# Gathering the experts' rows in four blocks of 128 slots, half of them inside the first steps

## The chip, the cores and the metric

The kernel runs on one core of a Trainium2 chip. The metric is device time in microseconds, from start to end of one execution. TensorE multiplies matrices, VectorE and ScalarE work on elements, GpSimd (POOL in the rows) adds and issues some loads, SyncE (SP) issues the rest, and 16 DMA engines move the data.

## The reference

Two layers over 256 tokens of 1024 values, all float32. Layer 0 mixes tokens by differential attention, layer 1 by a Conformer convolution; each is followed by a mixture of 32 experts, in four groups of eight.

```python
def hier_moe(h, w_rg, b_rg, w_re, b_re, w_gate, w_up, w_down):
    g_prob = softmax(t @ w_rg + b_rg)
    g_p, g_idx = lax.top_k(g_prob, 1)
    e_all = einsum('nd,gde->nge', t, w_re) + b_re
    e_top, e_idx = lax.top_k(<logits of the chosen group>, 2)
    w = g_p * softmax(e_top)
    for e in range(32):
        hid = silu(t @ w_gate[e]) * (t @ w_up[e])
        y = y + combine[:, e:e + 1] * (hid @ w_down[e])

x = x + mixer(rms_norm(x)); x = x + hier_moe(rms_norm(x))
```

Each expert has a gate and an up matrix of 1024 x 512 and a down matrix of 512 x 1024: three pieces of 2 MiB, 192 pieces in the two layers.

## The kernel before

**Weights.** `ring` holds nine pieces of 2 MiB in SBUF. SyncE (`load`, L269) issues the load of piece n once piece n-9 has been used (`piece_used`). The order is attention (8 pieces), experts of layer 0 (96), convolution (6), experts of layer 1 (96).

**Routing.** After the second normalisation of a layer, TensorE turns the normalised rows (`turn_rows`, L362), `hT` receives them with the gains, and TensorE computes the logits with experts on the partitions (L613). ScalarE copies them (L990), TensorE turns them to token by expert (L618), and VectorE (`route`, from L1288) adds the bias, picks the group and the two best experts. `first_of_max` marks the first expert that has the maximum, and in `beyond` all experts after it (L1316). The sum of the two marks is `t32`; `cum` adds up the two `beyond`. From these TensorE computes, with triangular and all-one matrices, each token's place within its expert (psum bank 6, columns 0 to 63) and its slot in the list of all 512 picks sorted by expert (columns 64 to 127), and the counts (L626 to L642). VectorE packs the two slots of each token (L1340), and `select` writes 0/1 matrices, 128 slots at a time (L1346, L1350).

**Gather.** `gather(k)` multiplies the rows `h` by a selection (L651), for one of eight blocks of columns: k 0 to 7 for slots 0 to 127, k 8 to 15 for slots 128 to 511 (384 columns at a time). VectorE and ScalarE copy in turns from three psum banks into `xg` with the gains (`rows_in`, L1427 and L1019). The rows of an expert lie together in `xg`; an expert takes 64 slots from its first (`stage`, L1412, reads `begin_i`). A count over 64 takes another branch, which does not occur with these inputs.

TensorE's order around it is written out by hand: eight gathers; the gate product of expert 0 (`up`, L664); four gathers; its up product; four gathers; then 31 steps, the first 30 of them in a loop of five by six. A step is: gate product of expert e, with the turning of the hidden rows of e-1 in its middle (L674); down product of e-1 (L695); up product of e; in every second step the turned combine weights (L682) and the combination (L706) into psum banks 0 to 3. `keep_awake` issues products that nobody reads (L369). `outs`, `combT`, `selw` and `hidT` lie over `h`, so `h` is lost when the steps begin.

**Convolution.** GpSimd waits until all 16 gathers of layer 0 are done, and then loads the convolution's parameters, the 512 KB output bias `b_out` last. After the last combination VectorE adds to x and raises `x_ready`. ScalarE squares each tile (L803), VectorE normalises it (L1070), TensorE turns it (L362), then turns the parameters (L499 to L503) and starts the products of the gated unit (L538, eight times 32 passes). VectorE copies the parameters, adds the bias to x (L1213), makes `blocks` (L1216), and begins with `glu(0)` (L1223) when ScalarE's sigmoid is there; then come the taps (L1244).

## Time and profile before

| | us |
|---|---|
| median of three runs (1250.6 to 1253.29) | 1251.62 |
| the profiled execution | 1251.42 |
| its span | 1249.7 |
| TensorE busy, matmul | 1164.4 (93%) |
| VectorE busy | 299.0 (24%) |
| ScalarE busy | 268.0 (21%) |
| GpSimd busy | 48.0 (4%) |
| DMA, mean over the span | 349 GB/s |
| chain that ended last: DMA ring<-in_moe_w_up | 25% |
| chain that ended last: PE L664 | 25% |

Busy shares are averages over stages with different limits. The chain is followed back from the last instruction to what released each step. A float32 matmul is two passes in the records, so x32 is 16 matmuls.

### The profile page before, as it was taken

To read this page: it belongs to the slowest core of one execution; us is meant where nothing else is said; L and a number is where in the kernel's file an instruction comes from. 1 tells how busy PE (TensorE), PEld (TensorE's weight loads), DVE (VectorE), ACT (ScalarE), POOL (GpSimd) and SP (SyncE) were. 2 spreads that over 40 slices of the span, in tenths; PEclk is the share of its full clock that TensorE was granted. 3 is DMA by queue.
4 is the path that set the end of the run, shared out by engine and by line. 5 is a ranking of instruction groups with operands and counts; after the bars stand their busy time and mean duration, and the time that the engine had idled before them with its cause. 6 is when DMAs were issued, how large, how long until landed. Compare 5 with 4: busy or idle time off the path is not lost.

```text
span 1249.7 us, 19188 instructions
## 1 busy us (share of the span) xinstructions
PE 1164.4 (93%) x7910; PEld 652.8 (52%) x7910; DVE 299.0 (24%) x784; ACT 268.0 (21%) x625; POOL 48.0 (4%) x51
## 2 busy tenths in 40 slices
PE   6998889999999989999989999999999998998997
PEld 3445465555555444444448755655555554444443
DVE  3365351111111111111138934311111111111111
ACT  2266421111111111111134552111111111111111
POOL 0000002000000000000004800000000000000000
PEclk9998999999999999999999999999999999999999
DMA  9783115999999999999999133399999999999995
GB/s 335 263 331 146 68 68 207 414 427 428 428 428 429 428 428 428 430 428 428 428 395 390 62 135 135 135 392 426 429 428 428 428 428 428 429 428 428 428 428 212
DMA packets 54296, 436.40 MB, mean 349 GB/s; under 512 B 16241, under 2 KB 16593, under 8 KB 29681
## 3 DMA queue, kind: packets, MB, share of 16 engines
q1 hardware_dynamic: 53584, 435.15, 84.1%
q0 software_dynamic: 672, 0.71, 0.2%
q8 instruction: 27, 0.44, 0.1%
q14 instruction: 13, 0.10, 0.0%
HBM read 434.79 MB, written 1.05 MB: 349 GB/s over the span
## 4 chain that ended last, share of the span: by engine, by line
PE 68%; DMA 26%; DVE 2%; ACT 2%; issue 1%; SPq 0%; DVEq 0%; ACTq 0%
DMA ring<-in_moe_w_up 25%; PE psum L664 25%; PE psum L695 11%; PE psum L706 7%; PE psum L459 6%; PE psum L538 5%; PE psum L479 2%; PE psum L651 2%; PE psum L584 2%; PE psum L674 2%; DMA ring<-in_diff_w_in 1%; PE psum L386 1%; PE psum L613 1%; PE psum L523 1%; PE psum L408 1%
## 5 line engine op out<-in xcount | busy, mean ns | idle before, releaser
L664 PE MATMUL psum<-ring,scratch 128*64 128x256 f32 x4096 | 478.9, 382 | 35.3 <-DMA ring<-in_moe_w_gate 18.0
L664 PEld LDWEIGHTS psum<-ring,scratch 128*64 128x64 f32 x4096 | 288.2, 137 | 211.3 <-issue 66.6
L695 PE MATMUL psum<-ring,h 128*64 128x512 f32 x1024 | 231.5, 594 | 12.2 <-DMA ring<-in_moe_w_down 11.1
L1416 DVE TENSOR_TENSOR scratch<-scratch,psum 128x256 f32<-128x256 f32 x64 | 38.3, 599 | 552.8 <-ACT scratch L1002 552.8
L1013 ACT ACTIVATE h<-psum 64x512 f32<-64x512 f32 x128 | 75.6, 591 | 319.9 <-PE psum L695 318.4
L695 PEld LDWEIGHTS psum<-ring,h 128*64 128x64 f32 x1024 | 73.1, 137 | 134.7 <-issue 127.9
L706 PE MATMUL psum<-h 128*128 128x512 f32 x256 | 118.4, 605 | 2.8 <-ACT h L1013 2.8
L459 PE MATMUL psum<-ring,hT 128*128 128x512 f32 x192 | 85.0, 594 | 1.5 <-DMA ring<-in_diff_w_in 1.5
L1006 ACT ACTIVATE h<-psum 128x256 f32<-128x256 f32 x64 | 24.6, 384 | 255.4 <-PE psum L674 255.4
L706 PEld LDWEIGHTS psum<-h 128*128 128x128 f32 x256 | 46.0, 189 | 61.9 <-issue 61.9
L1002 ACT ACTIVATE scratch<-psum 128x256 f32<-128x256 f32 x64 | 24.5, 383 | 175.5 <-PE psum L664 175.5
L1422 DVE COPY h<-psum 128x256 f32<-128x256 f32 x32 | 13.5, 423 | 189.8 <-PE psum L682 189.8
L538 PE MATMUL psum<-hT,ring 128*128 128x256 f32 x256 | 57.3, 387 | 0.0
L459 PEld LDWEIGHTS psum<-ring,hT 128*128 128x128 f32 x192 | 35.4, 190 | 41.3 <-issue 41.1
L1524 POOL TENSOR_TENSOR h<-h 128x512 f32<-128x512 f32 (+1 forms) x30 | 37.1, 1237 | 464.0 <-ACT h L937 460.0
L538 PEld LDWEIGHTS psum<-hT,ring 128*128 128x128 f32 x256 | 49.6, 194 | 7.5 <-issue 0.5
L674 PEld LDWEIGHTS psum<-con,scratch 128*64 128x64 f32 x1024 | 41.6, 138 | 10.2 <-DVE scratch L1416 2.0
L1244 DVE SCALAR_TENSOR_TENSOR psum<-scratch,psum 128x256 f32<-128x256 f32 x112 | 44.6, 483 | 0.1
L674 PE MATMUL psum<-con,scratch 128*64 128x64 f32 x1024 | 41.2, 222 | 1.5 <-DVE scratch L1416 1.5
L479 PE MATMUL psum<-ring,scratch 128*128 128x512 f32 x64 | 30.9, 628 | 1.3 <-ACT scratch L856 0.8
L1412 DVE COPY scratch<-scratch 128x512 f32 x64 | 27.3, 427 | 19.0 <-issue 17.0
L651 PE MATMUL psum<-scratch,h 128*128 128x384 f32 (+1 forms) x128 | 30.4, 394 | 0.0
(196 smaller groups left out, 640.8 us busy)
## 6 DMA issues: line engine op xcount, KB each, us to landing
ring<-in_moe_w_gate SPq DMA_DIRECT2D x64, 2048.0 KB, 31.4
ring<-in_moe_w_up SPq DMA_DIRECT2D x64, 2048.0 KB, 34.2
ring<-in_moe_w_down SPq DMA_DIRECT2D x64, 2048.0 KB, 34.7
ring<-in_diff_w_in SPq DMA_DIRECT2D x6, 2048.0 KB, 20.4
ring<-in_conv_w_in SPq DMA_DIRECT2D x4, 2048.0 KB, 30.9
ring<-in_diff_w_out SPq DMA_DIRECT2D x2, 2048.0 KB, 17.8
ring<-in_conv_w_out SPq DMA_DIRECT2D x2, 2048.0 KB, 20.1
x<-in_x SPq DMA_DIRECT2D x2, 512.0 KB, 4.1
```

The source lines that it names most:

```text
L459: mm = pe.matmul(psum[:, n % 2, :], hT[:, c, (n % 2) * P:(n % 2 + 1) * P], w[:, c, :], start=(c == 0), stop=(c == KC - 1))
L479: mm = pe.matmul(psum[:, 2 * t + n, :], att["qk"][:, t, (4 * half + c) * P:(4 * half + c + 1) * P], w[:, c, n * 512:(n + 1) * 512], start= ...
L538: mm = pe.matmul(psum[:, j, gate * T:(gate + 1) * T], w[:, c, j % 4 * P:(j % 4 + 1) * P], hT[:, c, :], start=(c == 0), stop=(c == KC - 1))
L651: mm = pe.matmul(bank, h[:, t, c, :], moe["sel"][:, t, at:end], start=(t == 0), stop=(t == NT - 1))
L664: mm = pe.matmul(psum[hf * SLOTS:(hf + 1) * SLOTS, bank, col:col + 256], rows_in[:, c, :], w[:, c, hf * 256:(hf + 1) * 256], start=(c == 0 ...
L674: mm = pe.matmul(psum[at, 6, f * SLOTS:(f + 1) * SLOTS], moe["hid"][:, f, :], ident[:, at], start=True, stop=True)
L695: mm = pe.matmul(psum[hf * SLOTS:(hf + 1) * SLOTS, 5, :], moe["hidT"][:, f, :], w[:, f, hf * 512:(hf + 1) * 512], start=(f == 0), stop=(f ...
L706: mm = pe.matmul(psum[:, 2 * hf + t, :], moe["combT"][:, t * P:(t + 1) * P], moe["outs"][:, hf * 512:(hf + 1) * 512], start=False, stop=la ...
L1013: nc.scalar.activation(moe["outs"][odd * SLOTS:(odd + 1) * SLOTS, hf * 512:(hf + 1) * 512], psum[hf * SLOTS:(hf + 1) * SLOTS, 5, :], ACT.C ...
L1244: ins = V.scalar_tensor_tensor(out=dst, in0=src, scalar=weight, in1=acc, op0=ALU.mult, op1=ALU.add)
L1416: V.tensor_tensor(moe["hid"].rearrange("q c k -> q k c"), moe["silu"].rearrange("q (k c) -> q k c", c=FC), psum[:, bank, 256:512].rearrang ...
L1524: nc.gpsimd.tensor_tensor(conv["acc"][:, both, :], conv["acc"][:, both, :], conv["prod"][:, n % 3, both, :], ALU.add).then_inc(C["pool_ste ...
```

## The change

There are four blocks of 128 slots instead of 128 and 384. A fill is a block and a range of column blocks with one psum bank; fill 1 is copied by ScalarE, all others by VectorE with one instruction. Fills 0 to 2 come ahead of the gate product of expert 0, fill 3 behind it, fill 4 behind its up product, and fills 5 to 8 at the start of steps 1 to 4. The first slots of the experts are summed from counts clipped at 64 by a product over the experts, so `cum` and `beyond` are gone. Logits are computed token by expert at once. `outs`, `selw` and `hidT` move to the end of `scratch`, `combT` to the router's weights, so `h` keeps the rows. As `h` and `scratch` are then in use longer, the convolution's parameters move into `h` and must be turned before the second tile is squared, and `b_out` moves over `cv` and is loaded when x is ready.

```diff
+FILLS = ((0, 0, 4, 5), (0, 4, 6, 6), (0, 6, 8, 7), (1, 0, 4, 5), (1, 4, 8, 6), (2, 0, 4, 6), (2, 4, 8, 6),
+         (3, 0, 4, 6), (3, 4, 8, 6))
+ACT_FILL = 1
+STEP_FILL = {1: 5, 2: 6, 3: 7, 4: 8}
...
+        conv["b_out"] = conv["cv"].rearrange("q a b -> q (a b)")[:, 0:D]
+        conv["rows"] = h[:, 1, 0:4, :]
...
             def convolution():
                 keep_awake(8)
+                pe.wait_ge(conv_params_loaded, 16 * (5 + STEPS))
+                pe.wait_ge(x_ready[2], 4)
+                pe.transpose(psum[:, 2, 0:40], conv["rows"][0:40, 0, :], ident[0:40, 0:40])
...
+                mm.then_inc(C["params_turned"], 1)
                 turn_rows(2)
...
-                    if j == 4:
+                    if j == 2:
                         pe.wait_ge(C["params"], 1)
                         pe.wait_ge(C["blocks"], 1)
...
-                        mm = pe.matmul(psum[0:CHOICES, 4 + 2 * t, 0:P], router_w[:, l, c, :],
-                                       hT[:, c, t * P:(t + 1) * P], start=(c == 0), stop=(c == KC - 1))
+                        mm = pe.matmul(psum[:, 5, 64 * t:64 * t + CHOICES], hT[:, c, t * P:(t + 1) * P],
+                                       router_w[:, l, c, :], start=(c == 0), stop=(c == KC - 1))
...
+                    mm = pe.matmul(psum[0:EXPERTS, 4, 0:P], picked[:, t, :], ones, start=(t == 0), stop=(t == 1))
+                mm.then_inc(m["counted"], 1)
+                both = picked.rearrange("q t e -> q (t e)")
+                for bank, last in ((6, True), (5, False)):
+                    pe.matmul(psum[:, bank, 0:64], before, both, start=True, stop=False)
+                    mm = pe.matmul(psum[:, bank, 32:64], ones, picked[:, 0, :], start=False, stop=last)
...
+                pe.wait_ge(m["clipped"], 1)
+                pe.matmul(psum[:, 5, 0:64].rearrange("q (a b) -> q a b", a=NT), moe["clipped"][0:EXPERTS, :],
+                          first_slot.unsqueeze(1).to_broadcast([EXPERTS, NT, EXPERTS]), start=False,
+                          stop=True).then_inc(m["pos"], 1)
...
+                def gather(n):
+                    at, c0, c1, bank = fill_at(n)
+                    for c in range(c0, c1):
+                        for t in range(NT):
+                            mm = pe.matmul(psum[:, bank, (c - c0) * P:(c - c0 + 1) * P], h[:, t, c, :],
+                                           moe["sel"][:, FILLS[n][0], t, :], start=(t == 0), stop=(t == NT - 1))
                     mm.then_inc(m["gathered"], 1)
...
                     rows_in, bank = moe["xw"][:, (k + 1) % 2], both_bank(k + 1)
+                    if isinstance(i, int) and e in STEP_FILL:
+                        pe.wait_ge(m["xg_dve"], STEP_FILL[e] - 1)
+                        pe.wait_ge(m["sel"], FILLS[STEP_FILL[e]][0] + 1)
+                        gather(STEP_FILL[e])
                     pe.wait_ge(m["xw"], e)
-                    up(at, lap, rows_in, bank, 0, lambda: turn_hidden(e - 1))
+                    up(at, lap, rows_in, bank, 0, {KC // 2: lambda: turn_after_fill(i, e)})
...
+                def turn_after_fill(i, e):
+                    if isinstance(i, int) and e in STEP_FILL:
+                        pe.wait_ge(m["xg_dve"], STEP_FILL[e])
+                    turn_hidden(e - 1)
...
-                for k in range(KC):
-                    gather(k)
+                for n in range(3):
+                    gather(n)
...
-                up(base, 0, first_in, both_bank(0), 0)
+                up(base, 0, first_in, both_bank(0), 0, {0: lambda: pe.wait_ge(m["xg_dve"], 1),
+                                                        4: lambda: pe.wait_ge(m["xg_act"], 1),
+                                                        6: lambda: pe.wait_ge(m["xg_dve"], 2)})
                 pe.wait_ge(m["sel"], 2)
-                for k in range(KC, KC + 4):
-                    gather(k)
+                gather(3)
                 up(base + 1, 0, first_in, both_bank(0), 256)
-                for k in range(KC + 4, 2 * KC):
-                    gather(k)
-                with pe.Fori(0, 5) as i:
+                gather(4)
+                for k in range(6):
+                    step(0, k)
+                with pe.Fori(1, 5) as i:
...
                         act.wait_ge(x_ready[ph], 2 * (t + 1))
+                        if ph == 2 and t == 1:
+                            act.wait_ge(C["params_turned"], 1)
...
-                for t in range(NT):
-                    act.wait_ge(m["logits"], t + 1)
-                    nc.scalar.activation(logits_T[:, t * P:(t + 1) * P], psum[0:CHOICES, 4 + 2 * t, 0:P],
-                                         ACT.Copy).then_inc(m["logits_out"], 1)
...
                 dve.wait_ge(C["params"], 1)
+                dve.wait_ge(conv_bias_loaded, 16)
...
-                    V.tensor_tensor(beyond, rev32, wide(st["first"], 2, [P, NT, EXPERTS]), ALU.is_lt)
...
+                dve.wait_ge(m["counted"], 1)
+                V.tensor_scalar(moe["clipped"][0:EXPERTS, :], psum[0:EXPERTS, 4, 0:P], float(SLOTS), None,
+                                ALU.min).then_inc(m["clipped"], 1)
...
+                more()
                 rows_in(0)
                 count()
                 rows_in(2)
+                dve.wait_ge(m["xg_act"], 1)
+                dve.wait_ge(m["xg_dve"], 2)
+                stage(1, 1)
                 select_more(1)
+                weights()
+                rows_in(3)
+                late()
+                select_more(2)
+                select_more(3)
+                hidden(0, both_bank(0))
                 rows_in(4)
+                dve.wait_ge(m["xg_dve"], 4)
+                stage(2, 0)
...
             def convolution():
+                pool.wait_ge(x_ready[2], 4)
+                pool.dma_start(conv["b_out"], p["conv_b_out"][0].partition_broadcast(P)).then_inc(conv_bias_loaded, 16)
...
-            pool.wait_ge(M[0]["gathered"], 2 * KC)
+            pool.wait_ge(M[0]["gathered"], len(FILLS))
```

## Rows read from the trace of the kernel before

**Rows 1.** Stretches: length, busy of PE, PEld, DVE, ACT, POOL, clock, DMA share, GB/s.

```profile
204.50:211.50 7.00, 4.77 (x52) 3.05 (x52) 0.85 (x2) 0.96 (x2) 5.95 (x11) 1.00 0.27 108
...
211.60:629.80 418.20, 396.59 (x3047) 211.00 (x3043) 49.31 (x107) 58.46 (x120) 3.18 (x5) 1.00 1.00 425
...
780.00:782.00 2.00, 2.00 (x6) 1.57 (x5) 1.27 (x8) 0.00 (x0) 0.00 (x0) 0.53 0.00 0
```

**Rows 2.** SyncE in order of time: the third, ninth, and layer 1's third issue.

```profile
211.61 0.33 SPq L269 DMA_DIRECT2D ring<-in_moe_w_gate  x1
...
237.52 0.33 SPq L269 DMA_DIRECT2D ring<-in_moe_w_gate  x1
...
813.33 0.33 SPq L269 DMA_DIRECT2D ring<-in_moe_w_gate  x1
```

**Rows 3.** Routing of layer 0 in order of time: start, us, instruction, idle before.

```profile
168.42 3.69 PE L613 MATMUL psum<-hT,router_w 128*36 128x128 f32 x32
...
172.14 0.27 ACT L990 ACTIVATE scratch<-psum 36x128 f32<-36x128 f32 x1 [1.48 <-PE psum L613]
...
172.82 0.23 DVE L1288 TENSOR_TENSOR scratch<-psum,router_b 128x72 f32<-128x72 f32 x1 [3.42 <-PE psum L618]
...
175.57 0.22 DVE L1316 TENSOR_TENSOR scratch<-con,stat 128x64 f32<-128x64 f32 x1
175.72 0.22 DVE L1317 TENSOR_TENSOR scratch<-con,stat 128x64 f32<-128x64 f32 x1
...
177.86 0.41 PE L626 MATMUL psum<-scratch,con 128*128 128x32 f32 x2 [0.64 <-DVE scratch L1322]
...
181.16 0.48 DVE L1346 TENSOR_SCALAR scratch<-con,stat 128x128 f32<-128x128 f32 x2
```

**Rows 4.** Gather and first products, in order of time, both layers.

```profile
168.16 0.69 DVE L1078 TENSOR_TENSOR hT<-psum,norm_gain 128x512 f32<-128x512 f32 x1 [0.82 <-PE psum L362]
...
182.39 4.02 PE L651 MATMUL psum<-scratch,h 128*128 128x128 f32 x32
...
187.04 3.67 PE L664 MATMUL psum<-ring,scratch 128*64 128x256 f32 x32 [0.64 <-ACT scratch L1019]
...
190.64 5.43 PE L651 MATMUL psum<-scratch,h 128*128 128x384 f32 x16
...
207.27 1.95 PE L664 MATMUL psum<-ring,scratch 128*64 128x256 f32 x16 [2.23 <-DVE scratch L1412]
...
782.03 4.68 PE L651 MATMUL psum<-scratch,h 128*128 128x128 f32 x32
```

**Rows 5.** Start of the convolution, in order of time.

```profile
644.35 3.62 PE L369 MATMUL psum<-con 128*128 128x256 f32 x16
...
646.21 1.06 ACT L803 ACTIVATE h<-x 128x1024 f32<-128x1024 f32 x1 [4.00 <-DVE stat L1487]
...
647.59 1.04 ACT L803 ACTIVATE h<-x 128x1024 f32<-128x1024 f32 x1
...
653.26 0.22 PE L499 MATMUL psum<-con,scratch 40*128 40x40 f32 x1 [1.34 <-DVE hT L1078]
...
654.06 18.22 PE L538 MATMUL psum<-hT,ring 128*128 128x256 f32 x76
...
654.72 2.36 DVE L1213 TENSOR_TENSOR x<-x,scratch 128x1024 f32<-128x1024 f32 x2
...
657.12 2.29 DVE L1216 TENSOR_TENSOR scratch<-con,psum 128x2048 f32<-128x2048 f32 x1
...
663.33 0.48 DVE L1223 SCALAR_TENSOR_TENSOR scratch<-psum,scratch 128x256 f32<-128x256 f32 x1 [3.93 <-ACT scratch L917]
```

**Rows 6.** Loads: KB each, us from issue to landing; last, all loads of the ring.

```profile
scratch<-in_conv_b_out POOLq DMA_DIRECT2D x1, 512.0 KB, 18.4
...
scratch<-in_conv_dw_w POOLq DMA_DIRECT2D x1, 3.0 KB, 7.4
...
DMA to landing us min/median/max: 7.5/32.2/41.4
```

More of the change, by code:

```diff
@@ L47 @@
 MEAN_BANK, VAR_BANK = 1, 4
-SCRATCH = 8320
-BEYOND = 8320 - 4 * P - D - 6168
+SCRATCH = 8384
 RING = 9
@@ L638, in experts @@
-                mm.then_inc(m["pos"], 1)
-                for at, counted in ((0, picked), (32, cum)):
-                    pe.matmul(psum[:, 4, at:at + 32], ones, counted[:, 0, :], start=True, stop=False)
-                    mm = pe.matmul(psum[:, 4, at:at + 32], ones, counted[:, 1, :], start=False, stop=True)
-                mm.then_inc(m["pos"], 1)
-                def gather(k):
-                    c, at, end, bank = gathered(k)
-                    if k >= 3:
-                        pe.wait_ge(m["xg_act" if k % 2 == 0 else "xg_dve"], (k - 3) // 2 + 1)
-                    for t in range(NT):
-                        mm = pe.matmul(bank, h[:, t, c, :], moe["sel"][:, t, at:end], start=(t == 0),
-                                       stop=(t == NT - 1))
+                picked = moe["t32"]
@@ new lines, in experts @@
+                first_slot = before[0:EXPERTS, 0:EXPERTS]
+                pe.wait_ge(m["clipped"], 1)
[3 more added lines that the diff above has]
+                for t in range(NT):
+                    pe.matmul(psum[:, 4, 0:EXPERTS], ones, picked[:, t, :], start=(t == 0), stop=(t == 1))
@@ new lines, in experts @@
+                pe.matmul(psum[:, 4, EXPERTS:2 * EXPERTS], moe["clipped"][0:EXPERTS, :], first_slot, start=True,
+                          stop=True).then_inc(m["pos"], 1)
+                def gather(n):
+                    at, c0, c1, bank = fill_at(n)
+                    for c in range(c0, c1):
+                        for t in range(NT):
+                            mm = pe.matmul(psum[:, bank, (c - c0) * P:(c - c0 + 1) * P], h[:, t, c, :],
+                                           moe["sel"][:, FILLS[n][0], t, :], start=(t == 0), stop=(t == NT - 1))
@@ L660, in up @@
                     for c in range(KC):
-                        if c == KC // 2 and between:
-                            between()
+                        if c in between:
+                            between[c]()
                         for hf in range(2):
@@ L1308, in route, with first_of_max @@
                 rev32 = wide(rev, 1, [P, NT, EXPERTS])
-                def first_of_max(mx, chosen, beyond):
+                def first_of_max(mx, chosen):
                     link(V.tensor_reduce(mx, ml, AX, ALU.max))
@@ L1315, in first_of_max @@
                     link(V.tensor_reduce(st["first"], chosen, AX, ALU.max))
-                    V.tensor_tensor(beyond, rev32, wide(st["first"], 2, [P, NT, EXPERTS]), ALU.is_lt)
                     link(V.tensor_tensor(chosen, rev32, wide(st["first"], 2, [P, NT, EXPERTS]), ALU.is_equal))
-                first_of_max(st["m1"], one, moe["cum"])
+                first_of_max(st["m1"], one)
                 link(V.scalar_tensor_tensor(out=ml, in0=one, scalar=-3 * BIG, in1=ml, op0=ALU.mult, op1=ALU.add))
-                first_of_max(st["m2"], two, moe["late"])
+                first_of_max(st["m2"], two)
@@ L1385, in late @@
                 def late():
-                    link(V.tensor_scalar(two, posm, float(SLOTS), None, ALU.is_ge))
+                    link(V.tensor_scalar(two, ml, float(SLOTS), None, ALU.is_gt))
                     link(V.tensor_tensor(moe["late"], two, comb, ALU.mult))
-                return positions, select_more, count, weights, late
+                return more, select_more, count, weights, late
             def experts(l):
@@ L1395, in experts @@
                 V.memset(moe["xg"][:, :, PICKS:], 0.0)
-                positions, select_more, count, weights, late = route(l)
+                more, select_more, count, weights, late = route(l)
                 def select_weighted(pair, at):
@@ L1421, in combine_in, with rows_in, step @@
                     dve.wait_ge(m["comb_turned"], pair + 1)
[L1422 to L1430 removed]
+                    V.tensor_copy(moe["combT"][l], psum[:, bank, 256:512]).then_inc(m["combT"], 1)
+                def rows_in(n):
+                    at, c0, c1, bank = fill_at(n)
+                    dve.wait_ge(m["gathered"], n + 1)
+                    V.tensor_tensor(moe["xg"][:, c0:c1, at],
+                                    psum[:, bank, 0:(c1 - c0) * P].rearrange("q (a b) -> q a b", a=c1 - c0),
+                                    wide(norm_gain[:, 2 * l + 1, c0:c1], 2, [P, c1 - c0, P]), ALU.mult).then_inc(
+                        m["xg_dve"], 1)
+                def step(i, k):
+                    e = 6 * i + (k + 1)
+                    if isinstance(i, int) and e in STEP_FILL:
+                        rows_in(STEP_FILL[e])
+                    if k % 2 == 1:
+                        combine_in(3 * i + k // 2)
+                    hidden(e, both_bank(k + 1))
+                    if isinstance(i, int) and e in STEP_FILL:
+                        dve.wait_ge(m["xg_dve"], STEP_FILL[e])
+                    stage(6 * i + (k + 3), (k + 3) % 2)
+                    if k % 2 == 0:
+                        select_weighted(3 * i + k // 2, 6 * i + k)
+                more()
                 rows_in(0)
```

196 lines of the change are left out of this document (75 added, 121 removed).

## The prediction

> **What bounds the kernel now.** I read first the stretches that compare what TensorE did with what the DMA engines did, then SyncE's issues, then the engines' instructions in order of time around each mixture of experts, and last the same around the start of the convolution. From 211.6 to 629.8 us the 16 DMA engines are 100% busy while TensorE is not [rows 1]. This is the weight stream: SyncE loads a 2 MiB piece as soon as the piece nine places earlier is used, and the two layers' 192 pieces pass through that ring. TensorE alone needs 25.91 us for six pieces (211.61 to 237.52 [rows 2]), the stream 6 x 4.95 us = 29.7 us (84 pieces lie between the release at 211.61 and the last `up` of the stage, whose landing TensorE awaits at 629.8: 418.2 / 84 = 4.98 us, of which I take 0.03 for the small parameter loads). So from the first release after which the DMA engines never pause, the end of a layer is fixed: that release plus 84 pieces. In the seven microseconds before 211.5 they are only 27% busy [rows 1]: the ring is full and TensorE is busy with routing and gathering. What counts is when the third release comes, in step 0's gate product: 211.61 in layer 0, 813.33 in layer 1 [rows 2]. Work taken from before it is worth its full length, work put behind it costs nothing as long as no later release falls behind the 4.95 us line.
>
> **The change, part by part.** All distances are within the profiled execution, 1251.42 us; the three timed runs have their median at 1251.62, 0.2 us above it.
>
> (1) Logits token by expert. Before, ScalarE copies the second tile's logits at 172.14, TensorE turns them, and VectorE adds the bias at 172.82 [rows 3]. Afterwards VectorE reads the product at the point where ScalarE did: 0.68 us less. The 16 products now load 128 columns and pass 36 instead of the reverse. Were loading the price, each pass would cost the 0.11 us of those below with 32 columns moving; the products of now take 3.69 us for 32 passes, 0.115 each [rows 3], so nothing is gained or lost.
>
> (2) `first_of_max` loses its `beyond` comparison, twice. The next instruction starts 0.15 us behind it [rows 3]: 0.30 us less. (The 0.22 us it is busy is the upper bound.)
>
> (3) Positions. Before, from the first position matmul to the first selection: 177.86 to 181.16 = 3.30 us [rows 3], of which ten matmuls of two passes at 0.11 take 2.2 us, the hop to VectorE some 0.3 and its own product, position and reduction 0.8. Afterwards: two matmuls that count, and VectorE starts the minimum at 0.65; done and back at TensorE by 1.0, which is itself busy with the other four matmuls until 2 x 0.22 + 4 x 0.22 = 1.32; the clipped matmul and the hop 0.22 + 0.2, VectorE goes on at about 1.75; then product 0.33 and reduction 0.33 us. Selection starts at 2.4: 0.9 us less. Bounds: 0.2 less if each of the three added hops costs 0.3 unhidden, 1.3 less if VectorE finds everything ready. The sum over groups and its reciprocal move into `weights`, which has until 197 us.
>
> (4) Gather. Before, from the first gather matmul to the third release: 182.39 to 211.61 = 29.22 us in layer 0, 782.03 to 813.33 = 31.30 in layer 1 [rows 2, 4]. A 384-column matmul pass takes 5.43 / 16 = 0.339 us, so a 128-column one 0.11, and eight matmuls (a fill of four column blocks) 16 passes = 1.75 us. The new order on TensorE: fills 0 to 2, 3.5 us, then 0.1 for the wait; `up` of the gate 3.6 [rows 4]; fill 3, 1.75; `up` 3.6; fill 4, 1.75; a wait until VectorE has copied fill 4, 0.1 + 0.69 (the copy of 128x512 with gains [rows 4]) + 0.05; fill 5, 1.75; step 0's gate product with its turned hidden rows, 4.34 (207.27 to 211.61 [rows 2, 4]). Sum 21.2 us: 8.0 less in layer 0, 10.1 less in layer 1. VectorE has before fill 3, from 1.8 on, two copies (0.69 and less), the three small instructions of `count`, one staging and one selection (its first half takes 0.48 [rows 3]): some 4.2 us, an estimate; it is done at 6.0, and TensorE asks at 7.2. The second release comes early enough: it would have to be 4.95 before the third and is 8.7 before.
>
> (5) Three fills sit behind the third release, in steps 2, 3 and 4, 1.75 us each. Up to the release at 237.52 there are two: 25.91 + 3.5 = 29.4 us against 29.7 on the line. Covered, with 0.3 us to spare there and more later. Were the cover gone, each excess microsecond is one of the total.
>
> (6) Outputs, combined weights and hidden rows move to other SBUF addresses: the same instructions, nothing. `h` stays whole until step 4; GpSimd's parameter loads start there, at about 240 instead of 205 us. They now share the saturated stream (0.19 MB, at 425 GB/s 0.45 us, small packets perhaps double), while the 0.52 MB bias (1.2 us) leaves it: 0.5 us less, between 0 and 1.
>
> (7) The parameters are turned ahead of the rows. TensorE leaves its idle products at 644.35 + 3.62 = 647.97, turns parameters for 0.8 us (653.26 to 654.06), and only then may ScalarE square the second tile, which it did at 647.59 [rows 5]: 1.3 us later. The 0.8 us behind the rows are gone: net 0.5 us more.
>
> (8) The bias load. It is now issued by GpSimd when x is ready (646.2 [rows 5] + 0.5 = 646.7), in the middle of the stream, and VectorE waits for it before bias additions and blocks, 2.36 + 2.29 us, behind which its first `glu` queues. VectorE did that from 654.72 and then stood until the `glu` at 663.33 [rows 5]. So the load costs nothing if it lands by 658.7, 12.0 us after issue; then one for one (TensorE's third product waits for the blocks as well, some 5 us later). The trace has this load at 18.4 us, but behind another one of its queue; the smallest of that queue, 3 KB, took 7.4 us as the stream started [rows 6]. I take 8 us, nearer to the small one because bytes are not what it waits for: no cost. At 18.4 us the cost is 6.4.
> The Trainium skill (DMA: Bandwidth & Descriptors, Queues, rings and completion order) says that each DMA engine takes turns between queues by whole packets of several descriptors, so a lone load waits for a few of the stream's packets and not for the pieces outstanding. The 7.4 us for 3 KB [rows 6] agrees; by that rule the bias is hidden.
>
> (9) Layer 1. The same: 0.68 + 0.30 + 0.9 + 10.1 = 12.0 us less. In 780 to 782 the granted clock is 0.53 [rows 1], between its levels of 1.2 and 2.4 GHz, while TensorE does the idle products ahead of the gather; I leave that loss in the sum. If it does not recur, the 32 passes of the gather take 4.02 instead of 4.68 us [rows 4] and begin earlier by up to the length that the six idle passes lost, some 1 us: up to 1.7 us more.
>
> Sum: layer 0 0.68 + 0.30 + 0.9 + 8.0 = 9.9; parameters 0.5; convolution +0.5; layer 1 12.0; together 21.9 us less. 1251.42 - 21.9 = 1229.5, and 0.2 to the median: **1229.7 us**.
>
> **The rivals.**
> Forecast: both releases come 10 to 12 us sooner and the stream carries it to the end. Chance 0.74; own range 1227 to 1233.
> Late bias: the load needs 12 to 20 us, as the 18.4 of [rows 6] allows; up to 6.4 us more, 1236. Against it, that row had another load ahead of it. Chance 0.10.
> Fills break the stream: if the waits around fills 5 to 8 (VectorE must copy one before TensorE turns hidden rows) cost over 0.3 us up to step 3, the DMA engines pause. With 1.5 us per fill and layer at two fills, 6 us more: 1236. For it, the small margin; against it, VectorE is 12% busy there (49.31 of 418 us [rows 1]). Chance 0.08.
> No gain, or slower: the bias waits as a piece of the ring does. The longest landing there is 41.4 us [rows 6]; then it lands at 688.1, the first `glu` comes at 692.8, 29.4 us late, and the time is 1229.7 + 29.4 = 1259. It decides from a landing of 34 us on. Against it: every load of GpSimd's queue in the same stream took 18.4 or less. Chance 0.04.
> The clock: TensorE's clock falls within the shortened stretches elsewhere than now. The loss in 780 to 784 was under 2 us; two such give 1233.5, and none gives 1227. Chance 0.04.
>
> **How the numbers follow.** Likeliest 1229.7. The low end 1226 has the clock loss gone, 1.3 for the positions in both layers and 1 for the parameters. The high end 1236.5 takes in the late bias and the broken stream. Outside remain the slow rival and mishaps together. A measurement of this kernel tells 0.2% (2.5 us) from no change. Faster holds all but the rival of no gain and its like: 0.95; same 0.02; slower 0.03.
>
> **What would show it.** The third release about 29 minus 10 us after the routing begins, and SyncE's issues after it never starving: DMA share 1.0 from some 202 us. The first release near 188. Fill 4's copy as the only wait of over 0.5 us ahead of it. The first `glu` of the convolution as far behind x_ready as now (17.1 us) plus 0.5. The bias landing in under 12 us. Wrong would make it: a landing above that, a DMA share below 0.98 in steps 1 to 4, or a low granted clock in the first products of step 0.

## The result, and the profile after

The changed kernel took 1237.78 us in the median of six runs (1233.5 to 1245.31), the kernel before 1251.57 us beside it: a ratio of 0.989 (95% interval 0.9863 to 0.9917), 13.8 us less. The forecast was 1229.7 us with 1236.5 as its upper end: the direction held, the size did not. The six times are 11.8 us apart, those of before 2.7; in later sets of 11 to 17 executions the kernel before spread over 4.9 to 7.4 us. The profiled execution of the changed kernel is its slowest: 1245.31 us, span 1243.6.

What the forecast saw as the lever is there. Three stretches of the changed kernel (columns as in [rows 1]), the first of the weight stream of layer 0, the second of layer 1, the third of the logits of layer 0:

```profile
208.80:627.20 418.40, 401.35 (x3094) 215.87 (x3090) 51.21 (x110) 58.44 (x120) 8.16 (x14) 1.00 1.00 424
806.40:1222.00 415.60, 400.27 (x3092) 215.46 (x3089) 51.22 (x110) 58.45 (x120) 0.00 (x0) 1.00 1.00 426
...
172.00:174.00 2.00, 2.00 (x11) 2.00 (x11) 0.00 (x0) 0.55 (x2) 0.00 (x0) 0.50 0.04 8
```

From the third release on the DMA engines are 100% busy in the mean of the stretch, as before. In the third row stands what was not foreseen: a granted clock of 0.50, the lower of TensorE's two levels, 1.2 instead of 2.4 GHz, in a stretch that had 1.00 before.

Routing and gather of layer 0 in order of time; the rows answer to [rows 3, 4], and SyncE's to [rows 2]:

```profile
164.12 1.04 PE L369 MATMUL psum<-con,h 128*128 128x128 f32 x8
...
169.65 6.38 PE L619 MATMUL psum<-router_w,hT 128*128 128x36 f32 x32
...
175.84 3.76 PE L604 MATMUL psum<-scratch 128*128 128x512 f32 x4
176.14 0.23 DVE L1299 TENSOR_TENSOR scratch<-psum,router_b 128x72 f32<-128x72 f32 x1 [5.42 <-PE psum L619]
...
179.39 3.27 PE L376 MATMUL psum<-con 128*128 128x256 f32 x12
...
180.78 0.15 DVE L1333 TENSOR_TENSOR stat<-stat 128x2 f32<-128x2 f32 x1
...
182.59 0.62 PE L628 MATMUL psum<-con,scratch 128*32 128x128 f32 x4
...
185.27 0.48 DVE L1359 TENSOR_SCALAR scratch<-con,stat 128x128 f32<-128x128 f32 x2
...
186.81 3.73 PE L652 MATMUL psum<-scratch,h 128*128 128x128 f32 x32
...
208.83 0.33 SPq L276 DMA_DIRECT2D ring<-in_moe_w_gate  x1
...
238.64 0.33 SPq L276 DMA_DIRECT2D ring<-in_moe_w_gate  x1
```

The 32 passes of the logits take 6.38 us instead of 3.69, so VectorE starts routing 12.0 us behind the first turned rows (164.12) and not 10.0 (172.82, 162.81 being the first turned rows before). The zeroing and idle products behind them run at the lower level too (3.76 us for 4 passes, 1.98 before), and TensorE is still in them when the picks are ready at 180.8: the first counting product starts 1.8 us later. From the first gather product on things go nearly as foreseen: 22.0 us from the first gather product to the third release, 29.22 before.

The start of the convolution in the changed kernel, against [rows 5], and the bias load against [rows 6]:

```profile
641.80 2.32 PE L376 MATMUL psum<-con 128*128 128x256 f32 x10
...
643.57 0.06 DVE L1509 MEMSET stat<- 128x2 f32 x1 [0.29 <-DVE x L1490]
...
645.27 1.46 PE L376 MATMUL psum<-con 128*128 128x256 f32 x6 [1.15 <-issue]
...
646.66 0.25 PE L504 MATMUL psum<-con,h 40*128 40x40 f32 x1
...
647.58 1.06 ACT L816 ACTIVATE h<-x 128x1024 f32<-128x1024 f32 x1 [2.44 <-PE psum L508]
...
652.77 2.36 DVE L1224 TENSOR_TENSOR x<-x,scratch 128x1024 f32<-128x1024 f32 x2
...
653.26 46.97 PE L545 MATMUL psum<-hT,ring 128*128 128x256 f32 x205 [1.34 <-DVE hT L1088]
...
663.43 0.49 DVE L1234 SCALAR_TENSOR_TENSOR scratch<-psum,scratch 128x256 f32<-128x256 f32 x1 [5.98 <-ACT scratch L930]
```

```profile
scratch<-in_conv_b_out POOLq DMA_DIRECT2D x1, 512.0 KB, 8.2
```

From x ready (643.57) to the first product it is 9.7 us instead of 7.9, and from there to the first `glu` 10.2 instead of 9.3. The bias is no part of it: it lands 8.2 us after its issue, before VectorE starts the bias additions at 652.77. But ScalarE's second square waits 2.44 us for the parameters: TensorE's idle products stop for 1.15 us after the tenth pass, waiting for nothing that the profile shows, and reach the parameters only at 646.7.

### The profile page after: what moved, and what is told of

It is laid out like the page before. It is cut to its first block, busy times and chain, and to the rows that moved or that the text cites. A ratio compares the mean times of both kernels' runs of the same rounds, so it can differ in the third digit from the quotient of the medians.

```text
span 1243.6 us, 19289 instructions
## 1 busy us (share of the span) xinstructions
PE 1171.5 (94%) x8018; PEld 666.0 (54%) x8018; DVE 302.6 (24%) x780; ACT 260.9 (21%) x609; POOL 47.5 (4%) x51
## 4 chain that ended last, share of the span: by engine, by line
PE 73%; DMA 23%; ACT 2%; DVE 1%; issue 1%; SPq 0%; ACTq 0%; DVEq 0%
PE psum L665 27%; DMA ring<-in_moe_w_up 19%; PE psum L696 12%; PE psum L707 7%; PE psum L466 6%; PE psum L545 5%; DMA ring<-in_moe_w_down 3%; PE psum L652 2%; PE psum L486 2%; PE psum L590 2%; PE psum L675 2%; PE psum L619 1%; PE psum L376 1%; DMA ring<-in_diff_w_in 1%; PE psum L393 1%
## 5 line engine op out<-in xcount | busy, mean ns | idle before, releaser
L665 PEld LDWEIGHTS psum<-ring,scratch 128*64 128x64 f32 x4096 | 285.1, 137 | 196.4 <-issue 54.0
L696 PE MATMUL psum<-ring,scratch 128*64 128x512 f32 x1024 | 231.3, 593 | 9.5 <-DMA ring<-in_moe_w_down 9.0
L696 PEld LDWEIGHTS psum<-ring,scratch 128*64 128x64 f32 x1024 | 73.1, 137 | 131.2 <-issue 123.4
L1021 ACT ACTIVATE scratch<-psum 64x512 f32<-64x512 f32 x128 | 75.6, 591 | 316.6 <-PE psum L696 315.0
L707 PE MATMUL psum<-scratch,router_w 128*128 128x512 f32 x256 | 118.4, 605 | 2.8 <-ACT scratch L1021 2.8
L1014 ACT ACTIVATE scratch<-psum 128x256 f32<-128x256 f32 x64 | 24.5, 383 | 267.1 <-PE psum L675 267.1
L707 PEld LDWEIGHTS psum<-scratch,router_w 128*128 128x128 f32 x256 | 46.0, 189 | 61.9 <-issue 61.9
L1010 ACT ACTIVATE scratch<-psum 128x256 f32<-128x256 f32 x64 | 24.5, 383 | 185.3 <-PE psum L665 185.3
L1436 DVE COPY router_w<-psum 128x256 f32<-128x256 f32 x32 | 13.5, 423 | 189.4 <-PE psum L683 189.4
L466 PEld LDWEIGHTS psum<-ring,hT 128*128 128x128 f32 x192 | 36.1, 194 | 41.6 <-issue 40.3
L652 PE MATMUL psum<-scratch,h 128*128 128x128 f32 x256 | 31.9, 279 | 1.6 <-DVE scratch L1441 1.6
L652 PEld LDWEIGHTS psum<-scratch,h 128*128 128x128 f32 x256 | 30.0, 192 | 6.1 <-issue 4.0
## 6 DMA issues: line engine op xcount, KB each, us to landing
ring<-in_moe_w_down SPq DMA_DIRECT2D x64, 2048.0 KB, 29.4
```

The costliest lines, as they stand in the source:

```text
L466: mm = pe.matmul(psum[:, n % 2, :], hT[:, c, (n % 2) * P:(n % 2 + 1) * P], w[:, c, :], start=(c == 0), stop=(c == KC - 1))
L652: mm = pe.matmul(psum[:, bank, (c - c0) * P:(c - c0 + 1) * P], h[:, t, c, :], moe["sel"][:, FILLS[n][0], t, :], start=(t == 0), stop=(t == ...
L665: mm = pe.matmul(psum[hf * SLOTS:(hf + 1) * SLOTS, bank, col:col + 256], rows_in[:, c, :], w[:, c, hf * 256:(hf + 1) * 256], start=(c == 0 ...
L696: mm = pe.matmul(psum[hf * SLOTS:(hf + 1) * SLOTS, 5, :], moe["hidT"][:, f, :], w[:, f, hf * 512:(hf + 1) * 512], start=(f == 0), stop=(f ...
L707: mm = pe.matmul(psum[:, 2 * hf + t, :], moe["combT"][l][:, t * P:(t + 1) * P], moe["outs"][:, hf * 512:(hf + 1) * 512], start=False, stop ...
L1021: nc.scalar.activation(moe["outs"][odd * SLOTS:(odd + 1) * SLOTS, hf * 512:(hf + 1) * 512], psum[hf * SLOTS:(hf + 1) * SLOTS, 5, :], ACT.C ...
```

## The experiments

Distances are between rows of a profiled execution, as in the rows above; "turn to route" runs from the first turned rows of a layer (L369) to VectorE's first routing instruction (L1299). The letters of the theories (A, B and on) are those of the expectations.

**The changed kernel again**, without an edit.

> The changed kernel, unaltered, for a second profile. Its six times spread from 1233.5 to 1245.3 us, those of before from 1250.6 to 1253.3. Theory A (the logits' narrow products let TensorE's clock fall to its lower level in both layers): 1236 to 1240, granted clock near 0.5 in the logits of at least one layer again, each pass there near 0.2 us. Theory B (0.2 us a pass is what such a product costs at any clock): the same time, the passes at 0.2 us also where the granted clock is 1.00. Theory C (the clock fell by chance in the one profiled execution): passes at 0.11 us and granted clock 1.00 in both layers, time near 1232.

1238.43 us (1233.81 to 1244.24, ratio 0.9886, interval 0.9846 to 0.9926). The new profile (span 1236.3) has what the first lacked: layer 0 with the clock up, layer 1 with it down. First the two logits, then stretches of each:

```profile
166.93 3.66 PE L619 MATMUL psum<-router_w,hT 128*128 128x36 f32 x32
```

```profile
760.11 6.63 PE L619 MATMUL psum<-router_w,hT 128*128 128x36 f32 x32
```

```profile
168.00:170.00 2.00, 2.00 (x21) 2.00 (x20) 0.00 (x1) 1.82 (x4) 0.00 (x0) 1.00 0.19 74
...
764.00:766.00 2.00, 2.00 (x11) 2.00 (x11) 0.00 (x0) 0.00 (x0) 0.00 (x0) 0.50 0.00 0
```

At clock 1.00 a pass takes 3.66 / 32 = 0.114 us, at 0.50 it takes 6.63 / 32 = 0.207. B falls. So does C: it happened again, in the other layer. The third release of layer 0 comes at 201.70, 40.3 us behind the first turned rows; before it was 48.8.
By the Trainium skill (TensorE: Matmul & The Clock Gate, LDWEIGHTS) the load of the stationary operand takes its columns divided by 1.2 GHz, an estimated 107 ns for 128; the 0.114 us at full clock agrees, the 0.207 us at the lower level does not, and there the measurement decides.
That such a product is bound by its load and not by the 36 columns that pass is seen in the next run: with 108 columns passing it takes 3.72 us for 32 passes instead of 3.66.

The ten times of the changed kernel in these two sets follow the granted clock of the whole execution: 0.985 and 0.986 with 1244.2 and 1245.3 us, 0.988 to 0.993 with 1236.1 to 1241.4, 0.995 with 1233.5, 1233.8 and 1234.5. The correlation is -0.94, about 1.06 us for each thousandth, and no time is over 3.2 us from that line.

**Wide logits.** The same numbers, but 108 columns pass:

```diff
-                        mm = pe.matmul(psum[:, 5, 64 * t:64 * t + CHOICES], hT[:, c, t * P:(t + 1) * P],
-                                       router_w[:, l, c, :], start=(c == 0), stop=(c == KC - 1))
+                        mm = pe.matmul(psum[:, 5, 256 * t:256 * t + 3 * CHOICES].rearrange("q (a b) -> q a b", a=3),
+                                       hT[:, c, t * P:(t + 1) * P],
+                                       router_w[:, l, c, :].unsqueeze(1).to_broadcast([P, 3, CHOICES]),
+                                       start=(c == 0), stop=(c == KC - 1))
```

> The changed kernel, but each logits product passes the router's 36 columns three times (108 columns), the copies going to columns nobody reads. A: the clock stays up, 32 passes in 3.6 to 3.9 us instead of 6.4 to 6.6, VectorE's first routing instruction 2.7 us sooner, the idle products out of the way when the picks are ready (1.7 us more) in each layer: 1229 to 1232. B: still some 0.2 us a pass, 1237 to 1238. C: no difference from the unaltered kernel beyond its spread.

1237.84 us (1235.12 to 1238.66, ratio 0.9879, interval 0.9863 to 0.9896), where A had 1229 to 1232. In the profile the passes are as A has them in both layers:

```profile
168.76 3.72 PE L619 MATMUL psum<-router_w,hT 128*128 128x108 f32 x32
```

```profile
761.72 3.72 PE L619 MATMUL psum<-router_w,hT 128*128 128x108 f32 x32
```

With the clock up, layer 1's third release comes 40.3 us behind its first turned rows (756.18 to 796.49; 51.75 before, 44.7 in the changed kernel). But the median did not move, only the spread shrank from over 10 us to 3.5. The profiled execution (1235.12) is the fastest of four; where the others lost 2 to 3.5 us no profile shows. Its profile also says what was left beside the logits: from x ready to layer 1's first turned rows it takes 118.2 us, where the kernel before took 115.5.

**Old logits.** Experts on the partitions again, with copies and turns:

```diff
-                        mm = pe.matmul(psum[:, 5, 64 * t:64 * t + CHOICES], hT[:, c, t * P:(t + 1) * P],
-                                       router_w[:, l, c, :], start=(c == 0), stop=(c == KC - 1))
+                        mm = pe.matmul(psum[0:CHOICES, 4 + 2 * t, 0:P], router_w[:, l, c, :],
+                                       hT[:, c, t * P:(t + 1) * P], start=(c == 0), stop=(c == KC - 1))
...
+                    mm = pe.transpose(psum[:, 5, 64 * t:64 * t + CHOICES],
+                                      logits_T[:, t * P:(t + 1) * P], ident[0:CHOICES, 0:CHOICES])
```

> The changed kernel with the logits as before: experts on the partitions, ScalarE's copies, TensorE's turns. A: the clock stays up, only the hops of 0.7 us a layer come back: 1230 to 1233, and 1 to 1.5 us slower than the wide products. B: the same 1230 to 1233, but some 6 us faster than the wide products. C: 0.7 us a layer slower than the unaltered kernel, 1239.

1242.25 us (1235.82 to 1244.54, ratio 0.9901, interval 0.9866 to 0.9937): above every range that was expected, though four executions do not tell it from the 1238.43 of the changed kernel. In layer 0 the clock is up and the distance from turn to route is 10.04 us, the 10.01 of before. In layer 1 the clock fell 0.3 us after the logits began (0.76, then 0.50, up again by 770), and the 32 passes took 5.35 us; it fell once more ahead of the gather. So the clock also falls without narrow products.

**New logits in the kernel before**, the rest of it untouched (the edit of the diff's logits alone).

> The kernel before with only the logits computed token by expert (no copies, no turns). A: the clock falls in the logits, VectorE starts routing 2 us later than before instead of 0.7 sooner, and the idle products delay the position products by up to 1.7 us more: 2 to 4 us slower per layer, 1255 to 1259. B: 2.0 us per layer slower, 1255 to 1256, with the idle products on time. C, and my prediction's term: 0.68 us per layer faster, 1250.

1250.23 us (nine runs, 1248.6 to 1256.66) against 1252.74 of before on that chip; ratio 0.9982, interval 0.9970 to 0.9994. A and B had 1255 and more, C 1250: by the total C holds, and in this kernel narrow logits cost nothing in the median. The step gives 0.8 to 3.8 us by the interval, which has the 1.4 of the prediction in it. The profiled one is the slowest, its layer 0 at 6.19 us for the logits and 1.5 us of waiting for the idle products.

**Squares aside.** ScalarE's squares of the second tile go into free columns, so they need not wait for the parameters:

```diff
-                        if ph == 2 and t == 1:
-                            act.wait_ge(C["params_turned"], 1)
+                    junk = h[:, t].rearrange("q c k -> q (c k)")
+                    if ph == 2 and t == 1:
+                        junk = conv["sig"].rearrange("q a b -> q (a b)")
...
+                if ph == 2 and t == 1:
+                    dve.wait_ge(C["params_turned"], 1)
```

> The changed kernel, but ScalarE writes the squares of the convolution's second tile into columns of scratch that are free then, and so need not wait for the parameters to be turned; VectorE waits for them where it writes the rows. Theory D (the wait of the squares is what the convolution's start costs: 9.7 to 10.4 us from x ready to the first product instead of 7.94): 7.1 to 7.5 us there, and 2 to 3 us off the total, 1235.5 to 1236.5. Rival E (it is the clock and TensorE's own lateness, not the wait): above 9 us there still, 1238.

1239.01 us (1235.12 to 1240.6, ratio 0.9893, interval 0.9873 to 0.9913). From x ready to the first product 8.35 us, between the two expectations and 1.35 less than 9.7; what is left comes from TensorE:

```profile
642.93 0.06 DVE L1512 MEMSET stat<- 128x2 f32 x1 [0.28 <-DVE x L1493]
...
644.95 1.46 PE L376 MATMUL psum<-con 128*128 128x256 f32 x6 [1.46 <-issue]
...
647.26 0.16 DVE L1082 RECIPROCAL stat<-stat 128x1 f32<-128x1 f32 x1 [1.08 <-PE psum L508]
...
651.28 9.09 PE L545 MATMUL psum<-hT,ring 128*128 128x256 f32 x41 [1.34 <-DVE hT L1091]
```

VectorE now waits 1.08 us for the parameters, behind a stop of 1.46 us. The clock, which is down for some 7 us here in the changed kernel, stays up, and the first `glu` follows after 7.7 us instead of 10.2: from x ready to layer 1's first turned rows it is 114.3 us instead of 118.1 and 118.2 (115.5 in the kernel before). So the stage gains 3.9 us, more than D had. The total did not: in the profile layer 0's logits ran at the low clock again (6.37 us), and against the second profile of the changed kernel the two weight streams took 2.8 us more, for which no cause was found.

**Both**, wide logits and squares aside.

> The logits products widened to 108 columns and the squares aside, together. D and A together: 1233 to 1235, no low clock in either layer's logits, and a spread of its times below 4 us. If the wide products gain nothing in the median, as the run with them alone has it: as the squares aside, 1235.5.

1232.28 us (1230.61 to 1236.74, ratio 0.9859, interval 0.9836 to 0.9882); once more on another chip, in the run further down, 1232.20. Alone neither moved the median, together they gain 6 us against the changed kernel. Its times stand with granted clocks of 0.994 to 0.998. Two parts of what was expected missed: the times are 6.1 us apart and not under 4, and the clock did fall in the logits of layer 0, for some 3.4 us (5.35 us for the 32 passes).

**Fills ahead.** All fills before step 0, the last four in banks 6 and 5 in turns:

```diff
-STEP_FILL = {1: 5, 2: 6, 3: 7, 4: 8}
+STEP_FILL = {}
...
                 gather(4)
+                for n in range(5, 9):
+                    pe.wait_ge(m["xg_dve"], {5: 4, 6: 3, 7: 5, 8: 6}[n])
+                    pe.wait_ge(m["sel"], FILLS[n][0] + 1)
+                    gather(n)
+                pe.wait_ge(m["xg_dve"], 8)
```

> The changed kernel with fills 6 to 8 (and 5) straight behind fill 4, ahead of step 0's products, in two banks in turns. Theory F (what stands behind the third release is covered by the weight stream, what stands before it is not): the third release 5.3 to 6.5 us later behind the first gather product (27.3 to 28.5 instead of 22.02), the ninth 25.9 behind the third instead of 29.82, 5 to 6 us a layer, 1249 to 1250. Rival (fills cost their length wherever they stand): no change, 1238.

1251.67 us (ten runs, 1244.37 to 1258.0, ratio 0.9998, interval 0.9979 to 1.0018): with the fills ahead the change gains nothing in the median, 1.7 us above the expected range.

```profile
194.27 0.33 SPq L276 DMA_DIRECT2D ring<-in_moe_w_down  x1
199.86 0.33 SPq L276 DMA_DIRECT2D ring<-in_moe_w_up  x1
215.13 0.33 SPq L276 DMA_DIRECT2D ring<-in_moe_w_gate  x1
...
241.03 0.33 SPq L276 DMA_DIRECT2D ring<-in_moe_w_gate  x1
```

The third release is 28.2 us behind the first gather product instead of 22.0, the ninth 25.9 behind the third instead of 29.8: 6.2 us a layer before the stream, 12.4 in all, and 13.2 measured between the medians. From the third release of layer 1 to the end it is 437.2 us, as in the changed kernel (437.2 and 437.1), although no fill lies in it any more; in layer 0 the stream to the last `up` is no shorter either (418.6 us against 418.4). F holds. What stands before the third release costs its length, what stands behind it does not.

**One idle product** instead of six behind the logits (`keep_awake(6)` to `keep_awake(1)`).

> The changed kernel with one idle product instead of six behind the logits. Theory A': where the clock falls, the six idle products delay the position products (1.6 to 1.8 us from the picks to the first one); with one they come in 0.15 us in every case, 0 to 1.7 us a layer less, 1236 to 1237. Rival: the idle products keep the clock up, and without them it is low in the position products and the gather; 1239 to 1243, and from the count product to the first selection above 3 us instead of 2.68.

1240.20 us (1238.9 to 1242.23, ratio 0.9914, interval 0.9893 to 0.9935). The counting product follows the picks at once (181.00 to 181.14 us) although the clock was low from 170 to 181, and the selection comes 2.68 us behind it: that half of A' holds. From the first turned rows to the third release it is 42.8 us where the clock falls, 44.7 with six idle products. The total does not gain, as the rival had it, and the four executions have granted clocks of 0.987 and 0.988. That the idle products buy the clock is still not shown: the rival's low clock in the position products and the gather is not in the profile (2.68 us, not over 3), and where the other executions lost theirs nothing shows.

At the start of the convolution this run shows something else:

```profile
640.78 3.62 PE L376 MATMUL psum<-con 128*128 128x256 f32 x16
644.33 0.25 PE L504 MATMUL psum<-con,h 40*128 40x40 f32 x1
```

TensorE does its sixteen idle passes without the stop and reaches the parameters 1.8 us after x ready (642.55), not 3.1. Nothing was changed there; TensorE's program is five products shorter ahead of it. With the old logits, two products longer, the stop comes after the eighth pass.

**Five idle products** instead of eight ahead of the convolution, with wide logits and squares aside.

> Logits widened and squares aside, and five idle products instead of eight ahead of the convolution. In the runs so far these eight (16 passes) stop after the tenth for 1.2 to 1.5 us in which TensorE waits for nothing the profile shows, so it reaches the parameters 1.3 us later than the kernel before would. Theory G (that stop and the passes behind it are what is left of the convolution's loss): from x ready to the first product 7.0 to 7.3 us instead of 8.3, 1 to 1.4 us off the total, 1231. Rival (fewer idle products let the clock fall there): the first product as early, but the first gated unit 9 to 10 us behind it instead of 7.7, 1233 to 1234.

1233.78 us (1230.01 to 1234.58, ratio 0.9849, interval 0.9823 to 0.9874). From x ready to the first product 8.04 us, 0.3 less than with eight and not 1.3: the stop stays after the tenth pass (1.37 us, now in front of the parameters), and behind it the clock fell (0.58 in 644 to 648). G's 7.0 to 7.3 us and 1231 both missed. The rival has the total, but the first `glu` comes 7.7 us behind the first product and not 9 to 10.

**Both once more**, beside it.

> The kernel with the logits widened and the squares aside once more, beside the one with five idle products on one chip. 1231 to 1234; the third release of each layer 22.0 us behind the first gather product, 11.5 us before that of the kernel before where the clock is up.

1232.20 us (1230.26 to 1236.7, ratio 0.9842, interval 0.9818 to 0.9866). Against the five idle products no difference that five runs could tell. The third release of layer 0 stands 22.10, that of layer 1 22.02 us behind the first gather product. Counted from the first turned rows they are 42.0 and 41.9 us, 6.8 and 9.8 less than before and not 11.5: the clock fell ahead of the gather in layer 0 and in the logits of layer 1.

**The kernel before with wide logits.**

> The kernel before, logits token by expert and widened to 108 columns. Theory A (narrow products keep the clock down once it is down, and let it fall more often): 32 passes in 3.7 us in both layers or at most 5.4 in one, 0.7 us a layer sooner than the kernel before, 1250 to 1251; narrower spread than that of the narrow logits alone (1248.6 to 1256.7). Rival (width makes no difference): some layer with passes over 6 us, and a time over 1255 among its runs.

1254.69 us (ten runs, 1248.71 to 1257.08) against 1252.25; ratio 1.0010, interval 0.9989 to 1.0031. The passes took 3.72 and 5.35 us, as A has it, but there is no gain in the total, the spread is as wide as with narrow logits, and five of the ten times are over 1255, the rival's sign (its other, a layer over 6 us, did not come): the profile has the clock down behind them, in the position products and the idle products ahead of the gather (0.50 in 180 to 184). Width alone does not keep the clock.

Over all profiles, narrow logits took over 6 us in 8 of 12 layers (3.7 to 4.1 in the others); those with 108 or 128 columns passing took 3.7 us in 9 of 14 and 5.35 in 5, never more. In all of these 13 slow layers the clock falls within 0.9 us of the first logits product, when TensorE has just waited 1.8 us for the second tile's rows (a wait that the 13 other layers have too). What differs is how long it stays down: some 10 us in each of the 8 narrow ones, some 3.4 in each of the 5 others. Three more narrow layers fell 3.0 to 3.4 us behind the first product, as the logits ended, and were up again some 3.4 us later. A narrow one 5.9 us behind its first logits product (the second profile of the changed kernel) and a wide one 4.5 us behind it (both edits, once more):

```profile
766.00:768.00 2.00, 2.00 (x6) 1.36 (x6) 1.08 (x7) 0.21 (x1) 0.00 (x0) 0.50 0.00 0
```

```profile
766.00:768.00 2.00, 2.00 (x12) 1.28 (x12) 0.99 (x6) 0.18 (x1) 0.00 (x0) 1.00 0.00 0
```

## Why the prediction was wrong, by its steps

Distances in us, from the profiles; "up" and "down" is the clock in the logits.

| step | before | forecast | changed kernel |
|---|---|---|---|
| (1) turn to route | 10.0 | 9.3 | 9.3 up, 12.0 down |
| (2) route to the difference of the picks | 5.0 | 4.7 | 4.6 |
| (3) that to first selection | 3.3 | 2.4 | 2.8 up, 4.5 down |
| selection to first gather product | 1.2, layer 1 2.2 | 1.2 | 1.5 |
| (4) that to third release, layer 0 | 29.2 | 21.2 | 22.0 |
| (4) the same, layer 1 | 31.3 | 21.2 | 22.0 |
| (5) third to ninth release | 25.9 | 29.4 | 29.8 |
| (6) third release to last `up`, layer 0 | 418.2 | 417.7 | 418.4 |
| third release to the end, layer 1 | 436.4 | 436.4 | 437.1 and 437.2 |
| (7) x ready to first product | 7.9 | 8.4 | 9.7 and 9.8 |
| first product to first `glu` | 9.3 | 9.3 | 10.1 and 10.2 |
| x ready to first turned rows of layer 1 | 115.5 | 116.0 | 118.1 and 118.2 |
| (8) bias load, issue to landing | 18.4 | 8 | 8.2 |

**Right:** what bounds the kernel and why the third release counts, shown by the fills ahead; the logits' hop and the two comparisons, with the clock up; the shape of the gather; the bias, hidden. Layer 0 at full clock gains 8.5 us of the 9.9 forecast, layer 1 with wide logits 11.4 of the 12.0, 0.6 of it because the loss between selection and gather in layer 1 (2.2 us), which the sum had left in, did not recur.

**Wrong in size, four terms.** In (3) TensorE's and VectorE's turns overlap less than supposed, and the idle products end 0.3 us behind the selection: 0.7 us a layer. In (4) a fill of eight matmuls takes 1.98 us from its start to that of the next product, where the sum had 1.75: 0.7 us for three of them, 0.8 in all. One reason lies in the sum itself, which rounded the pass of 5.43 / 16 / 3 = 0.113 us to 0.11. Here are the two fills ahead of step 0 in the second profile of the changed kernel; the wait for the copy of fill 4 is as forecast:

```profile
192.53 2.05 PE L652 MATMUL psum<-scratch,h 128*128 128x128 f32 x16
195.37 2.05 PE L652 MATMUL psum<-scratch,h 128*128 128x128 f32 x16 [0.79 <-DVE scratch L1441]
197.35 1.95 PE L665 MATMUL psum<-ring,scratch 128*64 128x256 f32 x16
```

The same fills make the third to ninth release 29.8 us instead of 29.4 and use up the margin of (5). The DMA engines move 303 GB/s in the two microseconds behind the ninth release, 434 in the two before:

```profile
238.80:240.80 2.00, 2.00 (x12) 0.63 (x10) 0.00 (x0) 0.00 (x0) 0.00 (x0) 1.00 0.96 303
```

Yet nothing of it is seen at the streams' ends: with the fills ahead the ninth release stands 3.9 us earlier, and the streams are no shorter. In layer 0 the stream misses 0.7 us, as the 0.5 us that (6) had GpSimd's loads give back is not there. In layer 1 it misses 0.6 to 0.8; every form of the changed kernel takes 436.9 us or more from that third release to the end, with and without fills behind it, the kernel before and its forms 436.1 to 436.4. Why is open.

In (7) TensorE reached the parameters 1.3 us later than its busy time had said, because of a stop in its own queue that the kernel before did not have there: 9.7 us instead of 8.4. With a program five products shorter the stop is gone, and it is 8.7. In each of the nine profiles with the stop a 16 KB packet of the queue that brings instructions lands 1.2 to 1.5 us before TensorE goes on. This fits a wait for its own instructions, but no run varied that alone, so the stop's cause stays open. Together these terms are 1.4 us in layer 0, 0.5 in layer 1, 1.4 in the streams and 1.3 in the convolution, some 4.6. They make 1229.7 into about 1234, which is where the fastest executions lie (1233.5 and 1233.8). That the agreement is this close is partly luck: the profiles differ by up to 3.8 us before the first turned rows of layer 0, where all kernels do the same.

**Wrong in kind: the clock.** The prediction put a loss by the clock at under 2 us and gave it 4 in 100. It read one fall of the kernel before, ahead of the gather of layer 1. There was another in layer 1's first products, ahead of the third release, which is part of why that layer took 31.3 us from the gather and not 29.2:

```profile
807.30:809.30 2.00, 1.99 (x10) 1.24 (x12) 0.43 (x1) 0.00 (x0) 0.00 (x0) 0.53 0.00 0
```

In the changed kernel the clock falls in the logits, for some 10 us at once, and in the convolution's start (0.50 in 652 to 658). A fall in the logits costs 2.7 us in them and 1.7 behind them, 4.4 a layer: 44.7 us from the first turned rows to the third release instead of 40.3, in the same kernel. The median is at 1238, and the profiled execution with the clock down in both layers is the slowest, 1245.3. That executions without a fall in the logits lie at 1234 is inferred, as none of them has a profile: their granted clock of 0.995 leaves some 12 us at the lower level, and a fall in the logits with that of the convolution, which all six profiles with the squares' wait have, needs about 17. In the convolution the fall comes with the squares' wait: with it TensorE stands idle for 2.2 us ahead of the second tile's turned rows, without it for 0.7; the clock then stayed up there in three of four profiles, and the stage took 3.9 us less.
The prediction compared the narrow product's load with the passes of now and wrote that nothing was lost. At one clock that is true (0.114 against 0.115 us). The step that failed is that it asked for no price at the lower level, where such a pass takes 0.207 us. Counted over all profiles, once the clock has fallen as the logits begin, it stays down three times as long with 36 columns passing as with 108 or 128, in 8 layers against 5 without an exception. It also fell in more of the narrow layers at all (11 of 12 against 5 of 14), but these kernels differ in other things too. Not shown is why it falls: it fell in the old logits too, and width alone gained nothing in the total. What each of the two edits gains is seen in its stage, 4.4 us for a slow layer and 3.9 for the convolution. Why their totals gain 6 us together and nothing singly stays open; which stretch the clock hits differs between executions, and only one of each set has a profile.

## What to carry to other kernels

Where a stream of transfers bounds a stage, look for the last release that the stream had to wait for: work before it costs its length, work behind it is free as long as the stream keeps its pace. Here two fills used up a margin of 1%, and even that cost nothing that was seen. And when products are reshaped so that loading the stationary operand takes the whole time, compare them at both levels of the clock, not only at the full one, with the queue behind them: idle products meant to keep the clock become a delay when it is down (1.8 us here).

## What the runs showed of the hardware

The same program differs by 11.8 us between executions, and the granted clock of the whole execution tells the time within 3.2 us. A product that is bound by its load (128 columns loaded, 36 passing) takes 0.114 us a pass at full clock and 0.207 at the lower level, so it slows down with the clock. After a fall at the start of the logits the lower level lasted some 10 us with 36 columns passing and some 3.4 us with 108 or 128. A software-queue load of 512 KB, alone in its queue, landed in 8.2 us in the middle of the saturated stream, where the same load had taken 18.4 us behind another of 124 KB. TensorE stopped for 0.8 to 1.8 us inside its idle products in nine profiles, waiting for nothing that the profile shows, and not in the one whose program was five products shorter ahead of them.
